# Gated linear attention's gate tiles between the steps of states and heads, and conv's first product in two matmuls a block

### What is the reference?

```python
def gla_chunked(q, k, v, g_log):
    ...
    A = jnp.where(tril, A, 0.0)
    o_intra = jnp.einsum('bhncs,bhnsv->bhncv', A, vc)
    b_last = bc[:, :, :, -1:, :]
    dS = jnp.einsum('bhnck,bhncv->bhnkv', kc * jnp.exp(b_last - bc), vc)
    decay = jnp.exp(b_last[:, :, :, 0, :])

    def step(state, inp):
        d, ds = inp
        return d[..., None] * state + ds, state
    ...
    o_inter = jnp.einsum('bhnck,bhnkv->bhncv', q_dec, s_prev)
    o = o_intra + o_inter
...
    gla_o = rms_norm(gla_o, gla_out_norm_g.reshape(GLA_HEADS, GLA_VALUE_DIM)).reshape(B, S, GLA_WIDTH)
    gla_out = gla_o * jax.nn.silu(gr)
    return jnp.concatenate([fox_out, gla_out], axis=-1) @ w_out
...
def conformer_conv(x, w_pw1, b_pw1, w_dw, b_dw, ln_g, ln_b, w_pw2, b_pw2):
    a = jax.nn.glu(x @ w_pw1 + b_pw1, axis=-1)
```

### What does the change do?

The four gate tiles, which ran in one go ahead of the state products, now run one by one: before the first states, between the states of the two pairs of heads, before head 0 and before head 1. They use the banks 2, 6, 7 and 1. The two last score products come later, the Silu is taken in place and tile by tile, and VectorE's readings stand between the state steps, the last one inside the loop over heads. conv_in gets `both=window_both`: two matmuls a block, the second half copied by ScalarE and added by VectorE before the scale.

```diff
--- before.py
+++ after.py
@@ -157,7 +157,7 @@
 HID0 = {"hidden0": 0, "hidden1": 16, "ffn_hidden0": 32}
 
 
-HALF0 = {"x_q": 0, "mlp_up0": 8, "mlp_down0": 24, "mlp_up1": 32, "mlp_down1": 48, "ffn_up0": 56}
+HALF0 = {"x_q": 0, "mlp_up0": 8, "mlp_down0": 24, "mlp_up1": 32, "mlp_down1": 48, "conv_in": 56, "ffn_up0": 72}
 
 
 OPERANDS = [("x", 8), ("gla", 4), ("x_q", 8), ("mlp", 8), ("hidden0", 16), ("hidden1", 16),
@@ -179,6 +179,7 @@
 OWN_Q, OWN_FFN = 0, 2
 BAND_U0, BAND_UNITS = 20, B_HEADS // 2
 PV_STEP = 3
+GLA_R_BANK = (2, 6, 7, 1)
 ATT_AFTER = {"fox": OUT0["gla_qk"], "x": OUT0["x_out"], "band": OUT0["band_q"]}
 
 
@@ -419,7 +420,6 @@
         g_a = a2("g_a", [P, 2, CTX])
         g_cum = a2("g_cum", [P, 2, CTX])
         g_o = a2("g_o", [P, 2, CTX])
-        gate_silu, _ = place("gate_silu", [P, GLA_HEADS, WIN], F32, a_at)
         resets, _ = place("resets", [P, CTX], F32, ssum_at)
 
 
@@ -999,11 +999,17 @@
                     pe.wait_ge(head_rstd, 8 + hd)
                 mm(ps[:, 0, 0:WIN], c_("ones1024"), sq[:, hd % 2, 0:WIN], start=True, stop=True).then_inc(head_stat, 1)
 
-            gla_a(0)
-            gla_a(1)
-            outputs("gla_r", a_hi, a_lo, (W0, WIN))
-            pe.wait_ge(acc_read, OUT0["mix_out"])
-            for p in range(2):
+            def gla_r(j):
+
+                t = TILE0["gla_r"] + j
+                wait_tile(t)
+                for k in range(KC):
+                    s = slice(k * P, (k + 1) * P)
+                    ins = three(ps[:, GLA_R_BANK[j], 0:WIN], w_hi[:, t % RING, s], w_lo[:, t % RING, s], a_hi[:, k, W0:CTX],
+                                a_lo[:, k, W0:CTX], k == 0, k == KC - 1)
+                ins.then_inc(tile_used, 1)
+
+            def gla_ds(p):
 
                 pe.wait_ge(k_tok_ready, p + 1)
                 for n in range(NCH - 1):
@@ -1013,7 +1019,9 @@
                                  k_tok[s0:s0 + 64, p, b, 64 * e:64 * e + 64],
                                  gv[s0:s0 + 64, b, (2 * p + e) * P:(2 * p + e + 1) * P], start=True, stop=True)
                 ins.then_inc(ds_ready, 1)
-            for hd in range(GLA_HEADS):
+
+            def gla_o(hd):
+
                 p, p0 = hd // 2, 64 * (hd % 2)
                 bank = 6 + hd % 2
                 pe.wait_ge(a_masked, hd + 1)
@@ -1021,6 +1029,9 @@
                 if hd >= 2:
 
                     pe.wait_ge(o_copied, hd - 1)
+                else:
+
+                    pe.wait_ge(acc_read, OUT0["gla_r"] + hd + 2)
                 for b, (start, rows) in enumerate(QB):
                     q = slice(start - W0, start - W0 + rows)
                     mm(ps[:, bank, q], gv[:, TB - len(QB) + b, hd * P:(hd + 1) * P], g_a[:, hd % 2, q], start=b == 0,
@@ -1031,11 +1042,30 @@
                     ins = mm(ps[:, bank, q], state[p0:p0 + 64, p, n, :], gq[p0:p0 + 64, p, q], start=False,
                              stop=n == NCH - 1, skip_group_check=True)
                 ins.then_inc(o_ready, 1)
-                if hd + 2 < GLA_HEADS:
-                    gla_a(hd + 2)
-                if hd >= 1:
-                    gla_stat(hd - 1)
-            gla_stat(GLA_HEADS - 1)
+
+            gla_a(0)
+            gla_a(1)
+
+            pe.wait_ge(acc_read, OUT0["gla_v"] + 2)
+            gla_r(0)
+            pe.wait_ge(acc_read, OUT0["gla_r"])
+            gla_ds(0)
+            gla_r(1)
+            pe.wait_ge(acc_read, OUT0["gla_r"] + 1)
+            gla_ds(1)
+            gla_r(2)
+            gla_o(0)
+            gla_r(3)
+            gla_o(1)
+            gla_a(2)
+            gla_stat(0)
+            gla_o(2)
+            gla_a(3)
+            gla_stat(1)
+            gla_o(3)
+            gla_stat(2)
+            gla_stat(3)
+            pe.wait_ge(acc_read, OUT0["mix_out"])
 
             outputs("mix_out", h_hi, h_lo, (0, WIN), ready=OP0["gla"] - 4, both=second_both(WIN))
 
@@ -1141,7 +1171,7 @@
                         conv_taps(m - 2)
 
             outputs("conv_in", a_hi, a_lo, (0, WIN), ready=OP0["conv"], after_first=lambda: stat("conv"),
-                    between=conv_between)
+                    between=conv_between, both=window_both)
             replicate(KC - 1)
             conv_taps(KC - 2)
             mean_of(KC - 3)
@@ -1440,13 +1470,19 @@
                 A_(tmp[:, 1, 0:2 * P], g_cum[:, p, CTX - 2 * P:CTX], ACT.Exp, scale=-1.0 / GLA_TAU).then_inc(g_exp, 1)
                 A_(tmp[:, 2, :], g_a[:, p, :], ACT.Exp, scale=1.0 / GLA_TAU).then_inc(g_exp, 1)
             for p in range(2):
-                splits("gla_r", p, p + 1)
                 act.wait_ge(k_turned, p + 1)
                 A_(k_tok[:, p, :, :].rearrange("p b n -> p (b n)"), ps[:, 6 + p, :], ACT.Copy).then_inc(k_tok_ready, 1)
-            splits("gla_r", 2)
-            act.wait_ge(acc_read, OUT0["gla_r"] + GLA_HEADS)
+            splits("gla_r", 0, 1)
+            nc.scalar.preload_act_table(ACT.Silu)
+
+            def gate(hd):
+                act.wait_ge(acc_read, OUT0["gla_r"] + hd + 1)
+                A_(gr[:, hd, :], gr[:, hd, :], ACT.Silu).then_inc(silu_ready, 1)
+
             for hd in range(GLA_HEADS):
-                A_(gate_silu[:, hd, :], gr[:, hd, :], ACT.Silu).then_inc(silu_ready, 1)
+                gate(hd)
+                if hd < 3:
+                    splits("gla_r", hd + 1, hd + 2)
             exp_and_ln()
             for t in range(GLA_HEADS + 2):
                 if t < GLA_HEADS:
@@ -1518,8 +1554,9 @@
                     .then_inc(conv_copied, 1)
 
             for m in range(KC):
-                split_hi(TILE0["conv_in"] + 2 * m + HI_AHEAD)
-                split_hi(TILE0["conv_in"] + 2 * m + 1 + HI_AHEAD)
+                for i in range(2):
+                    split_hi(TILE0["conv_in"] + 2 * m + i + HI_AHEAD)
+                    second_half("conv_in", 2 * m + i, 2 * m + i + 1, i, WIN)
                 act.wait_ge(acc_read, OUT0["conv_in"] + 2 * m + 2)
                 A_(tmp[:, 2, 0:WIN], tmp[:, 1, 0:WIN], ACT.Sigmoid, bias=v_("conv_b_pw1_2", 8 + m)).then_inc(hidden_sig, 1)
                 if m >= 1:
@@ -1946,11 +1983,9 @@
 
             dve.wait_ge(bias_out, 16)
             values("gla_v", lambda b, half: gv[:, b, :], GLA_HEADS * GLA_DV, TB)
-            for j in range(4):
-                split_lo(TILE0["gla_r"] + j + AHEAD)
+            def gate_values(j):
                 wait_acc("gla_r", j)
-                V.tensor_tensor(gr[:, j, :], ps[:, (OUT0["gla_r"] + j) % 4, 0:WIN], rstd[:, W0:CTX], ALU.mult)\
-                    .then_inc(acc_read, 1)
+                V.tensor_tensor(gr[:, j, :], ps[:, GLA_R_BANK[j], 0:WIN], rstd[:, W0:CTX], ALU.mult).then_inc(acc_read, 1)
 
             def mask(hd):
                 dve.wait_ge(a_ready, hd + 1)
@@ -1962,9 +1997,7 @@
                     ins = V.tensor_tensor(g_a[:, hd % 2, q], ps[:, 4 + hd % 2, q], c_("chunk")[:, P - rows:P], ALU.mult)
                 ins.then_inc(a_masked, 1)
 
-            mask(0)
-            mask(1)
-            for p in range(2):
+            def states(p):
 
                 dve.wait_ge(ds_ready, p + 1)
                 for n in range(1, NCH):
@@ -1978,7 +2011,21 @@
                     if n < NCH - 1:
                         me.link(ins)
                 ins.then_inc(states_ready, 1)
+
+            mask(0)
+            mask(1)
+            split_lo(TILE0["gla_r"] + AHEAD)
+            gate_values(0)
+            states(0)
+            split_lo(TILE0["gla_r"] + 1 + AHEAD)
+            gate_values(1)
+            states(1)
+            gate_values(2)
+            split_lo(TILE0["gla_r"] + 2 + AHEAD)
             for t in range(GLA_HEADS + 2):
+                if t == 1:
+                    gate_values(3)
+                    split_lo(TILE0["gla_r"] + 3 + AHEAD)
                 if t < GLA_HEADS:
                     dve.wait_ge(o_ready, t + 1)
                     if t >= 2:
@@ -1997,7 +2044,7 @@
                     if hd >= 2:
 
                         dve.wait_ge(operand_lo, OP0["gla"] + hd - 1)
-                    V.tensor_tensor(tmp[:, 2 + hd % 2, 0:WIN], g_o[:, hd % 2, 0:WIN], gate_silu[:, hd, :], ALU.mult)\
+                    V.tensor_tensor(tmp[:, 2 + hd % 2, 0:WIN], g_o[:, hd % 2, 0:WIN], gr[:, hd, :], ALU.mult)\
                         .then_inc(o_done, 1)
                 if t >= 2:
                     hd = t - 2
@@ -2074,8 +2121,9 @@
                 for i in range(2):
                     t, o = 2 * m + i, OUT0["conv_in"] + 2 * m + i
                     split_lo(TILE0["conv_in"] + t + AHEAD)
-                    wait_acc("conv_in", t)
-                    V.tensor_tensor(tmp[:, i, 0:WIN], ps[:, o % 4, 0:WIN], rstd[:, 0:WIN], ALU.mult).then_inc(acc_read, 1)
+                    dve.wait_ge(half_read, HALF0["conv_in"] + t + 1)
+                    me.link(V.tensor_tensor(tmp[:, i, 0:WIN], ps[:, o % 4, 0:WIN], half_of(i, WIN), ALU.add))
+                    V.tensor_tensor(tmp[:, i, 0:WIN], tmp[:, i, 0:WIN], rstd[:, 0:WIN], ALU.mult).then_inc(acc_read, 1)
 
```

### What does the profiler show before the change?

One profiled execution on the slowest core, in us unless ns is written; L12 is line 12 of the kernel. 1 busy time (PEld: TensorE's weight loads), 2 busy tenths in 40 slices (PEclk: granted clock), 3 DMA queues, 4 the chain that ended last, 5 costly groups with the idle time before them and its releaser, 6 DMA issues. The chain is left out here.

```text
span 919.2 us, 14646 instructions; the slowest of 8 cores (910.7 to 919.2 us)
## 1 busy us (share of the span) xinstructions
PE 859.6 (94%) x5842; PEld 730.2 (79%) x5842; DVE 555.0 (60%) x987; ACT 443.2 (48%) x816; POOL 10.6 (1%) x17
## 2 busy tenths in 40 slices
PE   3899999989899989999999999977999999988996
PEld 2777777879788879999999988877999999933332
DVE  3546555648666668998888744277777776541001
ACT  4553333437554536654556643375666665332220
POOL 2000010000000000000000000000000000000000
PEclk9999999968999999999999999987999999977998
DMA  8523811315255325666666552208997776697994
GB/s 238 197 92 120 144 47 36 107 43 179 96 207 183 115 65 188 207 218 201 208 215 214 182 162 94 71 4 281 340 314 240 221 251 229 208 316 271 329 330 160
DMA packets 48579, 168.22 MB, mean 183 GB/s; under 512 B 6352, under 2 KB 7584, under 8 KB 48512
## 3 DMA queue, kind: packets, MB, share of 16 engines
q1 hardware_dynamic: 47456, 163.93, 54.7%
q0 software_dynamic: 1056, 3.36, 2.5%
HBM read 165.43 MB, written 1.84 MB: 182 GB/s over the span
## 5 line engine op out<-in xcount | busy, mean ns | idle before, releaser
L1668 DVE TENSOR_TENSOR w_lo<-raw,w_hi 128x1024 fp32r<-128x1024 f32 x177 | 214.7, 1219 | 24.1 <-ACT w_hi L1238 22.3
L1238 ACT ACTIVATE w_hi<-raw 128x1024 fp32r<-128x1024 f32 x177 | 184.6, 1049 | 66.6 <-PE ps L759 33.3
L698 PE MATMUL ps<-h_x,w_hi 128*128 128x448 f32 (+1 forms) x624 | 199.0, 382 | 5.5 <-DVE h_x L2097 4.0
L700 PE MATMUL ps<-h_x,w_lo 128*128 128x224 f32 (+1 forms) x624 | 165.3, 265 | 0.0
L698 PEld LDWEIGHTS ps<-h_x,w_hi 128*128 128x128 f32 x624 | 120.6, 193 | 14.4 <-issue 4.0
L700 PEld LDWEIGHTS ps<-h_x,w_lo 128*128 128x128 f32 x624 | 122.8, 197 | 0.0
L698 PE MATMUL ps<-mid_x,w_hi 128*128 128x384 f32 x352 | 105.6, 372 | 2.2 <-DVE mid_x L2114 2.2
L690 PE MATMUL ps<-a_x,w_hi 128*128 128x224 f32 (+1 forms) x264 | 87.0, 329 | 20.2 <-DVE a_x L1701 15.4
L698 PE MATMUL ps<-a_x,w_hi 128*128 128x448 f32 x320 | 101.2, 376 | 0.0
L700 PE MATMUL ps<-mid_x,w_lo 128*128 128x192 f32 x352 | 89.6, 255 | 0.0
L700 PE MATMUL ps<-a_x,w_lo 128*128 128x224 f32 x320 | 84.2, 263 | 0.0
(11 more groups left out here) (311 smaller groups left out, 1316.6 us busy)
## 6 DMA issues: line engine op xcount, KB each, us to landing
raw<-in_weights SPq DMA_DIRECT2D x195, 512.0 KB, 4.5
raw_more<-in_weights SPq DMA_DIRECT2D x55, 512.0 KB, 8.0
raw_last<-in_weights SPq DMA_DIRECT2D x30, 512.0 KB, 13.7
raw_token<-in_weights SPq DMA_DIRECT2D x16, 512.0 KB, 13.7
raw_hidden<-in_weights SPq DMA_DIRECT2D x9, 512.0 KB, 9.6
h<-in_x_f SPq DMA_DIRECT2D x8, 256.0 KB, 10.2
band_bias<-bias_rows POOLq DMA_DIRECT2D x1, 1536.0 KB, 18.2
mem_f<-in_mem_f SPq DMA_DIRECT2D x1, 1024.0 KB, 7.2
```

The source lines that it names most:

```text
L698: mm(ps[:, o % 4, 0:2 * n].rearrange("p (a n) -> p a n", a=2), w_hi[:, t % RING, s], both(k), start=first, stop=False, skip_group_check=True)
L700: return mm(ps[:, o % 4, 0:n], w_lo[:, t % RING, s], x_hi[:, k, c0:c0 + n], start=False, stop=last, skip_group_check=True)
L1238: A_(w_hi[:, t % RING, :], raw_tile(t), ACT.Copy).then_inc(w_hi_ready, 1)
L1668: V.tensor_tensor(w_lo[:, t % RING, :], raw_tile(t), f32(w_hi[:, t % RING, :]), ALU.subtract)\
```

### What were the times without the change?

| what | before |
| --- | --- |
| median of 3 runs | 917.91 us (916.78 to 918.44) |
| the profiled execution | 921.17 us, span 919.2 us |
| TensorE matmul busy | 859.6 us, 94% of the span |
| VectorE busy | 555.0 us, 60% |
| ScalarE busy | 443.2 us, 48% |
| mean granted TensorE clock of the slowest core | 0.954 |

### What did the forecast say?

TensorE was taken to set the pace in both changed places. The sum was 917.9 - 1.3 (attention) - 2.4 (conv) = 914.2 us; the prediction was 914.0 us, 8 times in 10 between 909.0 and 917.2.

### What happened to the run time?

Change in run time: -0.51%.

Five runs of each kernel on the same chip gave a median of 914.04 us for the kernel after and 918.44 us for the one before. The ratio is 0.9949 with a 95% interval of 0.993 to 0.9969, so the change saves 4.7 us (2.8 to 6.4). One run of each (967.05 us, with a lower clock on one whole die, and 1017.89 us) fell far behind the others and is left out of the ratio.

A forecast was written before the change was run, and what follows sets the result against it.

The forecast's parts named there:

- the two places: Gated linear attention and conv's first product, where TensorE was said to set the pace; gains of 1.3 and 2.4 us.
- The wait that the gate tiles hide: Attention: gate tiles hide the 1.9 us wait ahead of the first head; TensorE then idles from about 191 to 195 us.
- the attention's term: Clock falls as before, heads 2 and 3 at half speed; mixer's product begins near 206.9 us instead of 208.1: 1.3 us gained.
- Conv's term: Conv's first product: chunks in two matmuls instead of three, 128 x 0.019 = 2.4 us; added copies and additions fit beside.
- Whether the gains reach the end: Stages between the two places: no transfer bounds them, so both gains, 1.3 and 2.4 us, should reach the end.
- The other side: Attention's last gate tile waits 8 us instead of 4, at half clock; conv's sigmoid chain delayed: about 920 us; slower 0.10.

### Why was the prediction right, and where a term was wrong?

The forecast was 914.0 us, and 914.04 was measured, a ratio of 0.9949 (0.993 to 0.9969). The direction, the two places and the total hold. The agreement to a tenth is luck: the attention was put at 1.3 us and gave about 3, conv was put at 2.4 and gave 1.8, and the two errors pull opposite ways. The forecast's own sum gave 914.2, and for the difference to 914.0 it has no term.

**The main cause** of the measured time is the attention's heads at a higher clock. Before, the granted clock fell to 0.50 at about 189.8 us on the slowest core, as head 0 began; after, it fell at 193 us, with heads 0 and 1 done. With the gate tiles moved alone the ratio was 0.997 (0.9956 to 0.9984), which is 2.8 us, and the stretch from the key transposes to the last statistic went from 34.7 to 31.8 us as a mean over the cores. That it is the clock was shown on the kernel before: 16 matmuls whose result nobody reads, put into the wait for the states, with nothing moved and no wait shortened, brought that stretch to about 32 us on four cores, where the clock then fell 20.3 to 21.1 us after the transposes instead of about 17, and to 28.5 on the other four, where it did not fall during the heads. Head 0 began no sooner there than before. Already in the kernel before, one core whose clock fell only 20.3 us after the transposes took 32.4 us where most took 35.1.

**The wait that the gate tiles hide.** The forecast said that they hide the 1.9 us wait for the states, and that a new chain (mask of head 2, last gate tile, Silu, a split, table load, square) puts about 4 us of waiting in its place. The chain came so but for one link: behind the last Silu ScalarE rounds no weight tile, its table load follows at once (Silu at 191.39 us, load at 191.79, square at 193.09). Such a rounding takes 1.04 to 1.06 us in this stage, and the wait is 2.97 us, not 4. Waits of TensorE thus went up, from 0.48 + 1.91 + 1.05 = 3.44 us to 2.97 + 1.05 = 4.02. So a shorter wait is not where the gain came from. When the last gate tile was read ahead of the mask, the wait shrank to 1.01 us and the ratio to before was 0.9931 (0.9913 to 0.9948).

**The step that failed: the attention's term.** The forecast reasoned that the clock falls as before and that heads 2 and 3 run at half speed, which is what happened, yet it set the mixer's product 34.1 us after the transposes, and it came after 31.9. Of the 2.2 us, 0.8 is the new wait, which ended that much sooner than I had added up. Another 0.5 us stood in the forecast without a row: from the first statistic to the mixer's product it took 10.3 us before (197.79 to 208.12) and the score product that now lies there took 1.1, which makes 11.4, where the forecast had 11.9. A further 0.95 us is an overlap that I had not thought of: with a score product behind a head's product, the pair took 4.00 us before and 3.05 after, both at a clock of 0.50. In the old order head 1 is followed by the score product of head 3, and the state part of the one and the whole of the other lie on the same 64 partitions (64 to 127); in the new order head 2, on partitions 0 to 63, is followed by that of head 3, on 64 to 127, and the trace shows their matmuls starting in between each other. At a clock of 1.00, seen with the unread matmuls added to either kernel, the pair took 2.14 us in the old order and 1.68 in the new one. The Trainium skill, in "TensorEngine Tiling (Array Packing)", section "Key Properties", says that "Different tiles can execute LdWeights and Matmul in parallel"; the two pairs of numbers agree.

Put together on the slowest cores, heads 0 to 2 with the score products among them went from 7.98 + 2.89 = 10.87 us to 1.58 + 1.76 + 3.05 = 6.39, which is 4.5 us less. Without the overlap, by the pairs' times of the old order, it would be 1.58 + 2.14 + 4.00 = 7.72, so about 3.1 us are the clock and 1.3 the overlap. Against that stand 0.6 us of added waiting and 0.5 us in front of it: the four gate tiles and the state products, now in six pieces instead of two, take 13.3 us instead of 12.95, the waits left out, and the first of them starts 0.1 us later. So the stretch to the mixer's product went from 35.3 to 31.9 us.

**Conv's term.** The forecast took 128 chunks times 0.019 us = 2.4 us. A chunk gained a little more than that: over a pair of later tiles, sixteen chunks, 10.00 - 9.66 = 0.34 us or 0.021 a chunk, which would be 2.7. But the forecast said that the added copies and additions fit beside TensorE, since both engines are under half busy. On the average over conv that nearly holds (VectorE is at 52% after), and behind the fourth tile no tile of this product waits. At the start it does not hold: VectorE comes out of a wait for the norm (1.65 us), makes one low part, and then can make the next only after it has read the first tile. That reading now waits 1.39 us for ScalarE's copy, which stands behind a table load of 1.28 us and a rounding of 1.06 us, and it takes two operations instead of one. The fourth tile then waits 0.56 us, or starts 0.7 us later than the tile before would let it. The first tile gains nothing, since its last block waits for the normed activations in both kernels (2.96 us from its first to its last block in either), and that is another 0.2 us. 2.7 - 0.7 - 0.2 leaves the 1.8 that was measured. From the last addition of the MLP to the last mean the stretch shrank by 1.8 us (79.7 to 77.9), alike in the whole change and with conv changed alone. By the slowest core conv alone gave 0.9996 (0.9976 to 1.0015), which doesn't tell its gain from none; the mean span over the cores was 1.5 us less, with a standard error of 0.4.

Why two matmuls are quicker than three for the same 672 columns: three weight loads become two. Matmuls of 224 columns, each with a load of its own, start 0.112 us apart. The Trainium skill, in "TensorE: Matmul & The Clock Gate", section "LDWEIGHTS (loading the stationary operand)", puts a load at its columns divided by 1.2 in ns, by which an estimate for 128 columns is 0.107 us. The rows of the loads in this trace last 0.19 us each, but they start 0.11 us apart and overlap, so it is this distance that the estimate comes close to. That the load sets the distance was argued and not tried by a run.

**Whether the gains reach the end.** The forecast said so because no transfer bounds the stages between. The stretches behind them did not grow (304.5 to 304.2 us, 191.1 to 190.7, 125.0 to 123.6), and the two local gains, 2.9 and 1.8 us, add up to the 4.7 us of the ratio, whose interval reaches from 2.8 to 6.4 us. For the attention alone the slowest core shows it (0.997, with 1 outside the interval), for conv alone only the mean over the cores does.

**The other side.** A wait of 8 us behind the last gate tile and a delayed sigmoid chain would have given 920 us; the wait was 2.97 us on the slowest core and no wait for the sigmoid appeared on TensorE.

### What carries over to other kernels?

Where small float32 matmuls follow dense ones, read the granted clock by stretch before counting waits. In this kernel the order of the work decided which small products ran at 2.4 GHz, and that was worth more than the wait it was meant to hide.

When work of one engine is pulled into a loop of another, look at where in that engine's own order it lands: one reading placed behind a mask instead of ahead of it cost 2 us of waiting here, and 3 us of the stretch.

An engine that is half busy over a stage can still be late at its start, just where it comes out of a wait of its own; price an added operation there apart, with what stands ahead of it in its own engine's order (here a table load and a rounding, 2.3 us).

### What did the runs show of the hardware?

The clock fell although TensorE had work. With the last gate tile read early, TensorE was idle for only 1.01 us, and the fall still came between 193 and 194 us, with a matmul busy all through that stretch; the last dense tile had ended about 4.5 us earlier. What ran since were the small float32 products of heads and scores.

The same kernel can do both. On the kernel before with 16 unread matmuls, four cores kept 1.00 into the mixer's product and four fell to 0.50 during the heads, and their stretches were 28.5 and about 32 us. Already in the kernel before, the clock of core 6 fell about 3 us later after the transposes than that of the others (20.3 us against 16.9 to 17.7), and it had 32.4 us where most had 35.1. So part of the spread between cores in this stage is when the clock happens to fall.

Products on opposite halves of the partitions ran partly at once: 3.05 us instead of 4.00 at 0.50, and 1.68 instead of 2.14 at 1.00, for a head's product and the score product behind it, of the same sizes, by whether the two lie on the same 64 partitions or not.
